# Attention stages worked in units of two heads, one from each group in the first of them

### What is the reference?

```python
s = jnp.einsum('bqhd,bkhd->bhqk', qb, k).astype(jnp.float32) * scale   # + a bias by distance in the first
p = masked_softmax(s, mask)              # softmax over the allowed keys, 0 elsewhere
o = jnp.einsum('bhqk,bkhd->bqhd', p, v)
...
o = g[..., 0:1] * o_c + g[..., 1:2] * o_s + g[..., 2:3] * o_w          # the first: three gated branches
```

### What was edited?

A unit is now two heads and one query tile, 32, 16 and 16 units. The scores of the two heads go to two neighbouring banks, two such pairs are in flight, and DVE's bias, maximum, reciprocal and gate each take both heads in one instruction. The scaling moves from ACT to DVE, in place; all copies of transposed blocks are on ACT, one per unit. The value products of a head pair follow two units after its last tile. In the first attention a unit pairs head j with head j+4: the two score products contract 64 rows each, rows 0 to 63 and rows 64 to 127, straight from `q`, so the zero-filled `xnT` is not made. Its output has other heads beside each other, so four tiles of the output weight are loaded in two halves of 64 rows. In `ThirdBranch` some products move to other banks and one of them later.

```diff
-                ins = nc.tensor.matmul(PS[:, banks[u % R], 0:(i + 1) * P], q[:, i * P:(i + 1) * P], k[:, 0:(i + 1) * P],
-                                       start=True, stop=job["extra"] is None)
...
+                for n in range(2):
+                    if u >= 2:
+                        pe.wait_ge(s["exped"], 2 * (u - 2) + n + 1)
+                    ins = nc.tensor.matmul(PS[:, u % 2 * 2 + n, 0:width(u)], pair["q"][n][:, i * P:(i + 1) * P],
+                                           pair["k"][n][:, 0:width(u)], start=True, stop=True)
                 ins.then_inc(s["scored"], 1)
             def turn(u):
...
+                if u >= 1:
+                    pe.wait_ge(s["placed"], u)
+                for n in range(2):
+                    pe.wait_ge(s["scaled"], 2 * u + n + 1)
+                    for kb in range(u % NT + 1):
+                        ins = nc.tensor.transpose(PS[:, 4 + n, kb * P:(kb + 1) * P], pr[:, u % 3, n, kb * P:(kb + 1) * P],
+                                                  C.ident[:, :])
...
-                nc.scalar.activation(pn[:, u % R, 0:(i + 1) * P], pr[:, u % R, 0:(i + 1) * P], ACT.Copy,
-                                     scale=st[:, 2, u % 8:u % 8 + 1]).then_inc(s["scaled"], 1)
...
+                nc.scalar.activation(pT[:, m % 2, :, 0:i + 1, i * P:(i + 1) * P],
+                                     PS[:, 4:6, 0:width(u)].rearrange("p n (k c) -> p n k c", c=P), ACT.Copy).then_inc(s["placed"], 1)
...
+                at = scores_of(u)[:, :, width(u) - w:width(u)]
+                nc.vector.tensor_tensor(at, at, bias[:, :, wb - w:wb], ALU.add).then_inc(s["biased"], 1)
                 dve.wait_ge(s["biased"], u + 1)
+                nc.vector.tensor_reduce(st[:, 0, u % 4], scores_of(u)[:, :, 0:width(u)], AX.X, ALU.max, negate=True).then_inc(s["maxed"], 1)
...
+                for n in range(2):
+                    nc.vector.tensor_scalar(pr[:, u % 3, n, 0:width(u)], pr[:, u % 3, n, 0:width(u)], st[:, 2, u % 4, n:n + 1], None,
+                                            ALU.mult).then_inc(s["scaled"], 1)
...
+                pairs.append(dict(q=[q[half, j] for half in halves], k=[k[half] for half in halves],
...
-            nc.gpsimd.memset(qz[HD:P, 0:4], 0.0)
-            nc.scalar.activation(qz[0:HD, 0:4], q[0:HD], ACT.Copy)
-            nc.vector.memset(qz[0:HD, 4:8], 0.0)
-            nc.vector.tensor_copy(qz[HD:P, 4:8], q[HD:P]).then_inc(s["queries"], 1)
```

More of the change, by code:

```diff
@@ L366, in _, with attention, width, scores_of @@
                 dve.wait_ge(s["normed"], first[gs[-1] + 1])
[L372 to L382, removed]
+def attention(nc, C, name, pairs, loads=None, beside=None):
+    U = NT * len(pairs)
+    VALUES = (6,) if beside else (6, 7)
+    VALUED = NT + 2
     with ExitStack() as mem, stage(
             nc, name, "scored biased maxed exped inv coef scaled turned placed valued stored " + (beside.sems if beside else "")) as (block, s):
[L385 to L388, removed]
+        pr = mem.enter_context(nc.sbuf_tensor(name + "_p", [P, 3, 2, SEQ], F32))
+        pT = mem.enter_context(nc.sbuf_tensor(name + "_pT", [P, 2, 2, NT, SEQ], F32))
+        st = mem.enter_context(nc.sbuf_tensor(name + "_st", [P, 4, 4, 2], F32))
         PS = C.PS
         stores = [0]
-        for m in range(pairs):
-            stores.append(stores[-1] + (1 if jobs[2 * m]["stop"] else 0))
+        for pair in pairs:
+            stores.append(stores[-1] + (1 if pair["stop"] else 0))
+        def width(u):
+            return (u % NT + 1) * P
+        def scores_of(u):
+            return PS[:, u % 2 * 2:u % 2 * 2 + 2]
         if loads is not None:
@@ L406, in scores @@
             def scores(u):
[L407 to L410, removed]
-                ins = nc.tensor.matmul(PS[:, banks[u % R], 0:(i + 1) * P], q[:, i * P:(i + 1) * P], k[:, 0:(i + 1) * P],
-                                       start=True, stop=job["extra"] is None)
-                if job["extra"] is not None:
-                    ins = nc.tensor.matmul(PS[:, banks[u % R], 0:(i + 1) * P], job["extra"][0], job["extra"][1][:, 0:(i + 1) * P],
-                                           start=False, stop=True)
+                pair, i = pairs[u // NT], u % NT
@@ L423, in turn @@
-                for kb in range(i + 1):
-                    ins = nc.tensor.transpose(PS[:, 3 + u % 2, kb * P:(kb + 1) * P], pn[:, u % R, kb * P:(kb + 1) * P],
-                                              C.ident[:, :])
+                if u >= 1:
[5 more added lines that the diff above has]
+                                                  C.ident[:, :])
@@ L426, in turn @@
                 ins.then_inc(s["turned"], 1)
             def values(m, kb):
-                both = jobs[2 * m], jobs[2 * m + 1]
-                bank, start, stop = 5 + both[0]["bank"], both[0]["start"], both[0]["stop"]
+                pair = pairs[m]
+                bank = VALUES[stores[m] % len(VALUES)]
                 if kb == 0:
[L432 to L444, removed]
+                    if pair["start"] and stores[m] >= len(VALUES):
+                        pe.wait_ge(s["stored"], stores[m] - len(VALUES) + 1)
@@ new lines, in values @@
+                    if pair["first"] is not None:
+                        for n in range(2):
+                            nc.tensor.matmul(PS[pair["rows"][n], bank, :], pair["first"][n][0], pair["first"][n][1], start=True, stop=False)
+                    pe.wait_ge(s["placed"], NT * (m + 1))
+                for n in range(2):
+                    ins = nc.tensor.matmul(PS[pair["rows"][n], bank, kb * P:SEQ], pair["v"](kb, n), pT[:, m % 2, n, kb, kb * P:SEQ],
+                                           start=kb == 0 and pair["start"] and pair["first"] is None, stop=kb == NT - 1 and pair["stop"])
@@ L445, in _ @@
+                ins.then_inc(s["valued"], 1)
+            for u in range(U + VALUED):
                 if u < U:
                     scores(u)
[L447 to L451, removed]
+                v = u - VALUED
+                if v >= 0:
+                    values(v // NT, v % NT)
+                if 0 <= u - 2 < U:
+                    turn(u - 2)
@@ L452, in _ @@
                 if beside:
-                    beside.tensor(pe, s, u)
+                    beside.tensor(pe, s, 2 * u)
+                    beside.tensor(pe, s, 2 * u + 1)
             if beside:
                 beside.tensor_end(pe, s)
-            pe.wait_ge(s["exped"], U)
+            pe.wait_ge(s["exped"], 2 * U)
             stay_busy(nc, C, 16 if beside else 5, 0)
@@ L461, in exps @@
             def exps(u):
-                i = u % NT
                 act.wait_ge(s["maxed"], u + 1)
[L464 to L473, removed]
-                nc.scalar.activation(pn[:, u % R, 0:(i + 1) * P], pr[:, u % R, 0:(i + 1) * P], ACT.Copy,
-                                     scale=st[:, 2, u % 8:u % 8 + 1]).then_inc(s["scaled"], 1)
+                if u >= 3:
+                    act.wait_ge(s["turned"], u - 2)
@@ L477, in place @@
+                for n in range(2):
+                    nc.scalar.activation(pr[:, u % 3, n, 0:width(u)], PS[:, u % 2 * 2 + n, 0:width(u)], ACT.Exp,
+                                         bias=st[:, 0, u % 4, n:n + 1], accum_out=st[:, 1, u % 4, n:n + 1]).then_inc(s["exped"], 1)
             def place(u):
-                if u % 4 not in (1, 2):
-                    return
-                j, i = u // NT, u % NT
+                m, i = u // NT, u % NT
                 act.wait_ge(s["turned"], u + 1)
-                if u >= 1:
-                    act.wait_ge(s["placed"], u)
@@ L485, in place @@
[L485 to L490, removed]
+                if m >= 2:
+                    act.wait_ge(s["valued"], NT * (m - 2) + i + 1)
+                nc.scalar.activation(pT[:, m % 2, :, 0:i + 1, i * P:(i + 1) * P],
+                                     PS[:, 4:6, 0:width(u)].rearrange("p n (k c) -> p n k c", c=P), ACT.Copy).then_inc(s["placed"], 1)
@@ L491, in _ @@
+            for u in range(U + 1):
                 if u < U:
                     exps(u)
[L493 to L496, removed]
+                if u >= 1:
+                    place(u - 1)
                 if beside:
-                    beside.scalar(act, s, u)
+                    beside.scalar(act, s, 2 * u)
+                    beside.scalar(act, s, 2 * u + 1)
             if beside:
@@ L503, in _, with maxed @@
         def _(dve):
[L504 to L507, removed]
+            def maxed(u):
+                bias = pairs[u // NT]["bias"]
+                wb = bias.shape[2]
+                w = min(wb, width(u))
                 dve.wait_ge(s["scored"], u + 1)
-                cols = slice((i + 1) * P - w, (i + 1) * P)
-                nc.vector.tensor_tensor(PS[:, banks[u % R], cols], PS[:, banks[u % R], cols], job["bias"][:, wb - w:wb],
-                                        ALU.add).then_inc(s["biased"], 1)
@@ new lines, in maxed, with scaled @@
```

(110 more changed lines are left out.)

29 lines of the change are left out of this document (5 added, 24 removed).

### What did one profiled run look like?

One profiled execution on the slowest core, in us unless ns is written; L12 is line 12 of the kernel. 1 busy time (PEld: TensorE's weight loads), 2 busy tenths in 40 slices (PEclk: granted clock), 3 DMA queues, 4 the chain that ended last, 5 costly groups with the idle time before them and its releaser, 6 DMA issues. The chain is left out here.

```text
span 2237.2 us, 32657 instructions
## 1 busy us (share of the span) xinstructions
PE 2081.9 (93%) x12325; PEld 1602.6 (72%) x12325; DVE 1278.2 (57%) x1807; ACT 986.6 (44%) x1298; POOL 185.0 (8%) x183
## 2 busy tenths in 40 slices
PE   7988778999999999998999999998999779998998
PEld 5764334778888878887877888787477448777776
DVE  3367756443233235444666666788377665456888
ACT  2126636342123222121666655675244553425874
POOL 0010000000000000000311001003112030002111
PEclk9999999999999999999999999999999899999999
DMA  8008010143144026012878778997411000227996
GB/s 255 17 20 302 1 27 30 61 133 104 63 121 127 29 80 207 1 38 86 273 272 285 275 267 284 355 392 281 119 64 41 12 1 1 77 80 223 405 376 253
DMA packets 221134, 337.59 MB, mean 151 GB/s; under 512 B 50325, under 2 KB 135477, under 8 KB 221022
## 3 DMA queue, kind: packets, MB, share of 16 engines
q1 hardware_dynamic: 213886, 315.74, 41.6%
q0 software_dynamic: 7136, 20.34, 2.4%
HBM read 308.02 MB, written 26.95 MB: 150 GB/s over the span
## 5 line engine op out<-in xcount | busy, mean ns | idle before, releaser
L1573 DVE TENSOR_TENSOR moe_pass_wL<-moe_pass_w,moe_pass_wH 128x2048 fp32r<-128x2048 f32 (+1 forms) x144 | 303.4, 2112 | 111.9 <-ACT moe_pass_wH L1494 111.8
L1494 ACT ACTIVATE moe_pass_wH<-moe_pass_w 128x2048 fp32r<-128x2048 f32 (+1 forms) x144 | 254.6, 1772 | 129.6 <-PE PS L579 92.6
L577 PE MATMUL PS<-moe_pass_wL,moe_pass_xgH 128*128 128x512 f32 (+1 forms) x384 | 147.3, 384 | 6.8 <-DVE moe_pass_wL L1573 4.5
L1573 DVE TENSOR_TENSOR hm_pass_wL<-hm_pass_w,hm_pass_wH 128x2048 fp32r<-128x2048 f32 x60 | 135.9, 2288 | 27.7 <-ACT hm_pass_wH L1494 27.7
L579 PE MATMUL PS<-moe_pass_wH,moe_pass_xgH 128*128 128x512 f32 (+1 forms) x384 | 142.7, 372 | 0.0
L578 PE MATMUL PS<-moe_pass_wH,moe_pass_xgL 128*128 128x512 f32 (+1 forms) x384 | 142.7, 372 | 0.0
L577 PE MATMUL PS<-xnT_low,ffn_upH 128*128 128x512 f32 x352 | 139.3, 396 | 0.3 <-PE PS L579 0.3
L579 PE MATMUL PS<-ffn_xH,ffn_upH 128*128 128x512 f32 x352 | 139.0, 395 | 0.0
L578 PE MATMUL PS<-ffn_xH,ffn_up_low 128*128 128x512 f32 x352 | 137.5, 391 | 0.0
L1494 ACT ACTIVATE hm_pass_wH<-hm_pass_w 128x2048 fp32r<-128x2048 f32 x60 | 112.0, 1910 | 14.5 <-PEq L1381 5.9
L909 DVE TENSOR_TENSOR ffn_hT<-ffn_sg,PS 128x512 f32<-128x512 f32 x22 | 15.1, 688 | 165.4 <-PE PS L579 165.4
(11 more groups left out here) (871 smaller groups left out, 4868.8 us busy)
## 6 DMA issues: line engine op xcount, KB each, us to landing
moe_pass_w<-in_moe_w_down SPq DMA_DIRECT2D x40, 1024.0 KB, 6.7
moe_pass_w<-in_moe_w_gate SPq DMA_DIRECT2D x32, 1024.0 KB, 7.2
moe_pass_w<-in_moe_w_up SPq DMA_DIRECT2D x32, 1024.0 KB, 7.7
hm_pass_w<-in_exp_w_gate SPq DMA_DIRECT2D x40, 512.0 KB, 7.6
hm_pass_w<-in_exp_w_up SPq DMA_DIRECT2D x40, 512.0 KB, 7.4
hm_pass_w<-in_exp_w_down SPq DMA_DIRECT2D x40, 512.0 KB, 7.4
od_W<-in_od_w_in SPq DMA_DIRECT2D x12, 1024.0 KB, 11.6
moe_pass_w<-in_moe_w_gate SPq DMA_DIRECT2D x16, 768.0 KB, 6.7
```

What stands on the lines that cost most here:

```text
L577: nc.tensor.matmul(out, lh, rl, start=start, stop=False)
L1494: nc.scalar.activation(wH[:, i % S, 0:n], w[:, i % R, 0:n], ACT.Copy).then_inc(s["high"], 1)
L1573: nc.vector.tensor_tensor(wL[:, i % S, 0:n], w[:, i % R, 0:n], f32(wH[:, i % S, 0:n]), ALU.subtract) \
```

### How fast was the old version?

| | us |
|---|---|
| time, median of 3 (lowest, highest) | 2239.47 (2234.81, 2244.09) |
| span of the profiled execution, first to last instruction | 2237.2 |
| PE busy in the span | 2081.9 (93%) |
| DVE busy | 1278.2 (57%) |
| ACT busy | 986.6 (44%) |
| mean granted TensorE clock, share of full speed | 0.983 |

### What did the forecast say?

The prediction took a round of hand-offs between engines, none full, to pace the first attention. Gains of 21 + 8 + 5 + 2 = 36 us off 2239 gave 2203 us, range 2184 to 2224.

### Faster or slower?

The kernel now needs 1.4% less time.

| | us |
|---|---|
| time, median of 4 (lowest, highest) | 2207.32 (2206.61, 2208.32) |
| the kernel before in the same comparison, median of 4 | 2241.51 (2234.81, 2244.09) |
| ratio, with its 95% interval | 0.9858 (0.9835 to 0.9881) |
| time and span of the profiled execution | 2206.61, 2205.1 |
| mean granted TensorE clock | 0.978 |

The account below looks back on a forecast made before the run.

Parts of the forecast that it names:

- What bounds the attentions: First attention: no engine full; a round of hand-offs, DVE carrying most steps, sets the pace, 1.77 us per head tile.
- Why the change shortens the round: Attentions: hand-offs and fixed costs halve; DVE loses block copies and half its small instructions; ACT's load also falls.
- DVE falls by about a sixth: DVE's work: it loses copies (11.1 us for the widest form) and half its small instructions, but gains the scaling.
- The first attention: First attention: 2.85 us per two-head tile instead of 3.53, over 32 tiles a gain of 21 us.
- the second: Second attention: no overlap of its scores and less fixed work to save; a gain of 8 of 58 us.
- Score products on half the rows overlap: PE, first attention alone: score products on different row halves can overlap, argued from sixteen 64-row products in 1.09 us.
- The scaling on DVE costs 15 to 20 us: DVE: 64 scalings of 320 elements on average, at 0.6 ns an element, take an estimated 15 to 20 us.
- The third attention: Third attention: partly paced by its interleaved work, so a gain of 5 of 79 us.
- The stage ahead: Ahead of the first attention: DVE's 1.76 us of zeros leaves its path, counted as a gain of 2 us.
- The way it could have ended slower: All stages: coarser units run as one chain, 3.75 us per two-head tile, about 2252 us; slower by over 0.5%: chance 0.04.

### Why was the prediction right, and where it missed?

The measured outcome is 2207.3 us, against 2203 predicted (2184 to 2224) and 2241.5 measured for the kernel before in the same comparison. The main cause is that in the first two attentions the units no longer wait for a round of hand-offs from engine to engine: ACT's wait for the maxima fell from 13.3 to 0.3 us in 50 us from the middle of the first. In the middle of the first attention DVE's busy share went from 79% to 96% (39.66 and 47.91 us of 50), so DVE is nearly full there, and that attention gave 24.5 us. In the middle of the second, PE went from 85% to 95% and DVE from 67% to 85%, beside a granted clock of 1.00 instead of 0.94, and it gave 9.4 us. Of the combinations that were run, only that of pairs, scaling on DVE and early copies gained, as these times of the whole kernel show:

| us | copies late | copies early |
|---|---|---|
| single heads, ACT scales (before: late) | 2241 | 2246 |
| single heads, DVE scales | 2266 | 2242 |
| pairs, ACT scales | 2266 | 2262 |
| pairs, DVE scales (changed: early) | 2237 | 2207 |

"Early" means that ACT copies the transposed blocks one turn sooner (a turn is one pass of an engine's list over the units); with pairs, right behind the exponentials of the next unit. Every kernel but the last is within 5 us of the kernel before or 21 to 27 us slower. The table is no clean grid. All pairs have the half-row score products in the first attention, another place for the value products, and one bank for these in the third. In "single heads, ACT scales" DVE's copies move with ACT's. In "pairs, ACT scales" DVE's copies move only within their turn, and DVE's store moves too.

The total came close partly by luck. The first two attentions gave 33.9 us where 29 were forecast, the third and the stage ahead gave 0.4 where 7 were forecast, and about 2 us were lost in stages that the forecast left out: the misses cancel.

Point by point:

- **What bounds the attentions, right.** The prediction said that no engine was full and a round of hand-offs set the pace. In the kernel before, copies placed one turn sooner shortened the first attention's statistics from 106.5 to 100.8 us with the same instructions. In the changed kernel ACT's copy placed one turn later, with no instruction added, brought back 30 us (2236.9 us) and ACT's wait for the maxima (20.5 us in 50). The Trainium skill, "Perfetto Trace Analysis", Optimization Strategy, advises to find the gaps on the engine of interest and what it waits for there, and to make those dependencies start sooner; the traces here agree, the copy that started sooner was worth 30 us.
- **Why the change shortens the round, incomplete.** The prediction put the gain down to half as many hand-offs and fixed costs and to a lighter DVE. It did not see the place of the copy in ACT's list, without which there is next to no gain. Pairs with the copies one turn later and the old division took 2266 us, with 105.7 us of statistics in the first attention against 106.5, so fewer hand-offs alone were worth next to nothing there. Where the step failed: it counted the hand-offs, and what mattered as well was how many units stand between an engine's answer and the list entry that waits for it.
- **DVE falls by about a sixth, too much.** In the windows of the first attention DVE was busy for 84.4 us before and 76.0 us after, a tenth less. The prediction did not say that DVE would be the engine nearest to full.
- **The first attention, -21 us forecast, -24.5 measured; the second, -8 and -9.4.** Both sizes were a little small. The forecast pace of the first attention, 2.85 us per two-head tile, was close: from its first score product to the next stage 32 tiles took 90.4 us, 2.82 each, against 114.9 us (3.59) before.
- **Score products on half the rows overlap, right.** The prediction gave the overlap no price of its own. With the products back on 128 rows the kernel took 2213.3 us, 6 us more: PE then is the busiest engine, 95% against 90% of DVE. The row it argued from, sixteen products in 1.09 us, is of products of 64 rows by 32 columns, so that rate was not the one to expect for 64 rows by 128 columns: four instructions took 1.13 us. On full rows the same four took 1.88 us. The Trainium skill, "TensorEngine Tiling (Array Packing)", When to Use Tiling, names a contraction of 64 as the case for two row tiles; the trace agrees, 1.13 us against 1.88.
- **The scaling on DVE costs 15 to 20 us, a little low.** It measured 21.9 us in the sum over the four widths (7.1 + 6.0 + 4.9 + 3.9), since each instruction has about 0.2 us on top of its elements: 0.284 us at 128 and 0.484 us at 512.
- **The third attention, -5 us forecast, +0.2 measured: wrong.** The prediction took the interleaved work as a reason to halve the gain. In fact the change leaves one bank for the value products there, and PE waited 9.0 us in one place until DVE had worked through an interleaved product of 3.2 us, the maximum and the scaling to the store that frees it. With that store at the start of DVE's turn the kernel took 2199.6 us, 7.7 us less, and DVE's statistics of the stage 67.5 us instead of 75.5. This was the term that failed.
- **The stage ahead, -2 us forecast, -0.6 measured.** DVE's zeros did leave its path: its first reduction starts at 156.53 instead of 158.30 us. But PE has 36 filler products there, sized for the old wait; they run to 165.0 us, and the transposes that DVE's result was ready for start at 164.85. This is read from the two traces; a shorter filler was not tried.
- **The way it could have ended slower** was a single chain through coarser units. It did not happen as shipped, and the kernel with copies one turn later shows how near it is: 2237 us. The price put on it, a loss of 14 us at 3.75 us per two-head tile, was a wrong sum: it set 3.75 against the 3.53 us of the first attention alone. The three attentions together took 250 us for 64 tiles, 3.9 each, so 3.75 would have been no loss.

Timeline of the stage ahead in the changed kernel (start, us, engine, line): DVE's last product ends at 163.3 us, PE's filler at 165.0:

```profile
156.29 8.72 PE L73 MATMUL PS<-ones,ident 128*128 128x128 f32 x72
156.53 1.22 DVE L2336 TENSOR_REDUCE ev_cs_m<-PS 128x32 f32<-128x1024 f32 x1 [0.22 <-PE PS L2287]
...
162.09 1.23 DVE L2346 TENSOR_TENSOR ev_cs_sc<-ev_cs_sc,ev_cs_m 128x1024 f32<-128x1024 f32 x1
...
164.85 1.04 PE L2294 MATMUL PS<-ident,ev_cs_sc 128*128 128x128 f32 x8
```

Still open: pairs with ACT scaling and late copies lost 27 us. Of these, 21 lie behind the last statistics of the three attentions, where PE's clock was lower (0.61 behind the first, against 1.00 before); the sixteen value instructions behind the first took 4.5 us there and 2.4 before. How much of the rest is order and how much is the clock (0.84 in the middle of the first attention with late copies and 0.76 with early ones, against 1.00) was not separated. What the early copy would be worth without the half-row products was not tried. That DVE now paces the first attention is read from its busy share and the waits; no run took work off DVE there.

### What carries over to other kernels?

Where engines hand units round and none of them is full, write down for each list how many units stand between a result and the entry that waits for it; moving one entry by one turn can be worth as much as the whole rewrite (30 us here). Parts of such a change tested alone can all look like losses (+27, +27, +5 us here, the pairs with their half-row products) though together they gain 34, so try the combinations before a part is dropped. When the number of banks for a result falls to one, look where the copy that frees it stands in its engine's list, above all if other work is interleaved there; and when a wait gets shorter, look at the filler that was sized for it (a shorter one was not tried here).

### What did the runs show of the hardware that was not expected?

DVE's scaling between SBUF tiles takes longer while GpSimd works. In the first attention, with GpSimd idle, 512 elements took 0.484 us on average; in the third, where GpSimd works for part of the time, 0.829 us. Within the third attention two scalings of 256 elements took 0.62 us together with GpSimd idle and 3.25 us beside its products. Groups by form of the third attention, then the timeline at a pair with GpSimd idle and around the slowest pair, all of the changed kernel:

```profile
L512 DVE TENSOR_SCALAR s_fox_p<-s_fox_p,s_fox_st 128x512 f32<-128x512 f32 x8 | 6.3, 829 | 0.1
L512 DVE TENSOR_SCALAR s_fox_p<-s_fox_p,s_fox_st 128x256 f32<-128x256 f32 x8 | 5.1, 679 | 0.1
```

```profile
1729.83 0.62 DVE L512 TENSOR_SCALAR s_fox_p<-s_fox_p,s_fox_st 128x256 f32<-128x256 f32 x2
...
1762.95 3.32 POOL L3248 TENSOR_TENSOR rw_Bt<-rw_Bt,rw_enL 128x1024 f32<-128x1024 f32 x1
...
1765.51 3.25 DVE L512 TENSOR_SCALAR s_fox_p<-s_fox_p,s_fox_st 128x256 f32<-128x256 f32 x2
1766.23 2.38 POOL L3249 TENSOR_TENSOR rw_Kt<-rw_al,rw_enL 128x1024 f32<-128x1024 f32 x1
1768.69 0.68 DVE L518 COPY s_yT<-PS 128x512 f32<-128x512 f32 x1
```

So moving this scaling from ACT to DVE costs more where GpSimd has work than where it is idle. The Trainium skill, "SBUF — State Buffer", section "SBUF: two separate sides", describes a port pair that one of DVE and GpSimd holds for a whole instruction while the other is blocked; the trace agrees in that DVE's slow pair ends at 1768.76 us, just behind GpSimd's product at 1768.61.

The granted clock fell at the end of the first attention in the changed kernel, to 0.55 (mostly the lower level, 1.2 GHz) from 250 to 257 us, after PE had been busy for 8.4 us in the ten before. In the kernel before, PE had been busy for 8.0 us in the ten before 279 us and the clock stayed at 1.00; why it fell in the changed kernel is not shown. The sixteen value instructions of the tail took 4.37 us in the changed kernel and 2.38 us in the kernel before:

```profile
252.29 4.37 PE L440 MATMUL PS<-ev_nsa_pT,ev_front 128*64 128x512 f32 x16 [1.11 <-ACT ev_nsa_pT L475]
```

```profile
279.40 2.38 PE L439 MATMUL PS<-ev_nsa_pT,ev_front 128*64 128x512 f32 x16 [0.79 <-DVE ev_nsa_pT L539]
```
